# A position-bias table made first, key pages and sample queries ahead of the index scores, and a value tile amid the samples' scores

## What was changed

The bias products move from the score blocks to the very beginning, before the first projection. Their two inputs are loaded four times, into four groups of 32 partitions, right behind the first slab, and product h uses group h mod 4. VectorE makes the factors and, in place of ScalarE, copies the eight banks out, all before its split of the tokens; the staging area of the table moves to where the index scores will lie, so VectorE's scores wait until it has been written to DRAM. GpSimd issues 14 of the 32 page transfers after its second slab split and the rest after the third; ScalarE's splits 3 and 4 move into the first value slab. VectorE lays out the samples' queries before the scores. The first value tile goes between the samples' scores and their sums. The two small sample-bias steps move from score blocks 10 and 11 to 4 and 6.

```diff
--- before.py
+++ after.py
@@ -125,7 +125,8 @@
 
 
 INDEX_BLOCKS = [(j, k0) for j in range(TQ) for k0 in range(0, P * (j + 1), 512)]
-BIAS_STEPS = {**{2 + h: ("bias", h) for h in range(H)}, 10: ("sbias", 0), 11: ("sbias", 1)}
+PAGES_AHEAD = 14
+BIAS_STEPS = {4: ("sbias", 0), 6: ("sbias", 1)}
 
 
 def att_order():
@@ -164,14 +165,16 @@
                 b.add(("col", slab, m, n), by[m])
         b.last_of_slab[slab] = len(b.by) - 1
 
-    def token_rows(slab, by, first=1):
-        for t in range(first):
+    def token_rows(slab, by, first=1, ahead=None):
+        for t in range(first if ahead is None else ahead):
             b.add(("row", slab, t), by)
         b.add(("part", slab), by)
         for t in (first, TQ, *range(first + 1, TQ)):
             b.add(("row", slab, t), by)
         b.last_of_slab[slab] = len(b.by) - 1
 
+    for h in range(H):
+        b.add(("bias", h), "dve")
     cols(SL_QI)
     cols(SL_KI, (0,))
     for n, (j, k0) in enumerate(INDEX_BLOCKS):
@@ -183,10 +186,11 @@
             b.add(BIAS_STEPS[n], "act")
     for k in range(2):
         b.add(("sindex", k), "act")
+    b.add(("row", SL_V, 0), "act")
     for k in range(2):
         b.add(("sisum", k), "dve")
-    for s in (SL_V, SL_V + 1):
-        token_rows(s, "act")
+    token_rows(SL_V, "act", 1, 0)
+    token_rows(SL_V + 1, "act")
     for s in range(SL_Q, SL_RW + 7):
         cols(s)
     for kind, u in att_order():
@@ -536,8 +540,8 @@
         OHS = words(G0 + KT * TOK + 3 * P, NT, LS)
         RBI = words(G0 + KT * TOK + 3 * P + NT * LS, NT, H * NT)
         RBW = words(G0 + KT * TOK + 3 * P + NT * LS + NT * H * NT, H, P)
-        BST = words(G0, H, 3 * P)
-        assert H * 3 * P <= HP * TOK and KT * TOK + 3 * P + NT * LS + NT * H * NT + H * P <= IX0 - G0
+        BST = words(IX0, H, 3 * P)
+        assert H * 3 * P <= NIX and KT * TOK + 3 * P + NT * LS + NT * H * NT + H * P <= IX0 - G0
         KIP = words(G0 + HP * TOK, NB // 2, PAST)
         QIB = words(G0 + HP * TOK + NB // 2 * PAST, NB // 2, 2 * NT * IH)
         SRL = words(G0 + HP * TOK + NB // 2 * PAST + P, LS)
@@ -566,7 +570,7 @@
 
 
         consts_in = sem("consts_in")
-        tables_in = sem("tables_in")
+        tables_in, lookup_in = sem("tables_in"), sem("lookup_in")
         x_in = [sem(f"x_in{q}") for q in range(4)]
         x_hi, x_lo = sem("x_hi"), sem("x_lo")
         slab_in = [sem(f"slab_in{s}") for s in range(NSTAGE)]
@@ -2231,26 +2235,26 @@
                 sp.dma_start(STG[w % NSTAGE], i["slabs"][w]).then_inc(slab_in[w % NSTAGE], 16)
 
             load_slab(0)
+            for g in range(4):
+                sp.dma_start(RB[NBUCKET * g:NBUCKET * g + NBUCKET], i["rb"]).then_inc(lookup_in, 16)
+                sp.dma_start(OHT[NBUCKET * g:NBUCKET * g + NBUCKET], i["oht"]).then_inc(lookup_in, 16)
             for q in range(4):
                 sp.dma_start(XF[:, 2 * q:2 * q + 2, :], i["xt"][:, 2 * q:2 * q + 2, :]).then_inc(x_in[q], 16)
             load_slab(1)
             sp.dma_start(CON, i["consts"]).then_inc(consts_in, 16)
             sp.dma_start(PAR, i["params"]).then_inc(consts_in, 16)
-            sp.dma_start(RB[0:NBUCKET], i["rb"]).then_inc(consts_in, 16)
             sp.dma_start(PTB, i["page_table"]).then_inc(pt_in, 16)
-            sp.dma_start(OHT[0:NBUCKET], i["oht"]).then_inc(tables_in, 16)
             sp.dma_start(OHS[0:NBUCKET], i["ohs"]).then_inc(tables_in, 16)
             load_slab(2)
+            emptied(sp, ("bias", H - 1))
+            sp.dma_start(biasd, BST.rearrange("p a b -> p (a b)")).then_inc(bias_out, 16)
+            sp.wait_ge(bias_out, 16)
+            skew = bass.AP(biasd.tensor, biasd.offset + P - 1, [[3 * P * H - 1, P], [3 * P, H], [1, 2 * P]])
+            sp.dma_start(BIAS, skew).then_inc(bias_in, 16)
             load_slab(3)
             emptied(sp, ("col", SL_KI, 0, 2))
             sp.dma_start(o["kit"], KI[0:D, :]).then_inc(kit_out, 16)
             for w in range(4, SL_RW + 5):
-                if w == 6:
-                    emptied(sp, ("bias", H - 1))
-                    sp.dma_start(biasd, BST.rearrange("p a b -> p (a b)")).then_inc(bias_out, 16)
-                    sp.wait_ge(bias_out, 16)
-                    skew = bass.AP(biasd.tensor, biasd.offset + P - 1, [[3 * P * H - 1, P], [3 * P, H], [1, 2 * P]])
-                    sp.dma_start(BIAS, skew).then_inc(bias_in, 16)
                 if w == SL_RW + 1:
                     emptied(sp, ("row", SL_V + 1, TQ - 1))
                     sp.dma_start(o["v"][0:T].rearrange("(t p) n -> p t n", p=P), VT[:, 0:TQ, :]).then_inc(v_out, 16)
@@ -2292,7 +2296,8 @@
 
             def bias(h):
                 b = open_bank(pe, ("bias", h))
-                mm(b[:, 0:3 * P], RBW[0:NBUCKET, h, :], OHT[0:NBUCKET, :], True, True).then_inc(filled, 1)
+                g = slice(NBUCKET * (h % 4), NBUCKET * (h % 4) + NBUCKET)
+                mm(b[:, 0:3 * P], RBW[g, h, :], OHT[g, :], True, True).then_inc(filled, 1)
 
             def sbias(k):
                 k0, kn = ((0, PAST), (PAST, NS))[k]
@@ -2375,6 +2380,10 @@
                         if q == 3:
                             last.then_inc(filled, 1)
 
+            pe.wait_ge(lookup_in, 16 * 8)
+            pe.wait_ge(tables_ready, 1)
+            for h in range(H):
+                bias(h)
             first_cols(SL_QI)
             pe.wait_ge(slab_lo, SL_KI + 1)
             for n in range(3):
@@ -2389,7 +2398,7 @@
                     last = nc.tensor.transpose(b[0:tn, IH * t:IH * t + IH], WIT[D:D + IH, P * t:P * t + tn], IDN[D:D + IH, D:D + IH])
                 last.then_inc(filled, 1)
 
-            pe.wait_ge(consts_in, 48)
+            pe.wait_ge(consts_in, 32)
             emptied(pe, ("col", SL_KI, 0, 2))
             for n, (j, k0, kn) in enumerate(IJ):
                 for h in range(IH):
@@ -2399,10 +2408,10 @@
                     if (n, h) == WI_STEP:
                         index_weights()
                 if n == 2:
-                    pe.wait_ge(tables_in, 32)
+                    pe.wait_ge(tables_in, 16)
                     pe.wait_ge(tables_ready, 2)
                 if n in BIAS_STEPS:
-                    {"bias": bias, "sbias": sbias}[BIAS_STEPS[n][0]](BIAS_STEPS[n][1])
+                    sbias(BIAS_STEPS[n][1])
 
             pe.wait_ge(qib_ready, 8)
             pe.wait_ge(kip_in, 16 * NB * PG)
@@ -2412,13 +2421,14 @@
                     rhs = KIP[:, g, :] if k == 0 else KI[:, T:TOK]
                     last = mm(b[32 * g:32 * g + 32, 0:(PAST if k == 0 else NS)], QIB[:, g, :], rhs, True, True)
                 last.then_inc(filled, 1)
+            rows(SL_V, xl, xh, ts=(0,))
             pe.wait_ge(srl_weighted, 1)
             for k, (k0, kn) in enumerate(((0, PAST), (PAST, NS))):
                 b = open_bank(pe, ("sisum", k))
                 mm(b[0:NS, 0:kn], SELS, SRL[:, k0:k0 + kn], True, True).then_inc(filled, 1)
-            for w in (SL_V, SL_V + 1):
-                rows(w, xl, xh, ts=(0,))
-                token_rows(w, xl, xh, PARTV)
+            token_rows(SL_V, xl, xh, PARTV)
+            rows(SL_V + 1, xl, xh, ts=(0,))
+            token_rows(SL_V + 1, xl, xh, PARTV)
             for w in range(SL_Q, SL_RW + 7):
                 cols(w)
 
@@ -2474,10 +2484,6 @@
                 chain[0] += 1
                 ins.then_inc(act_chain, 1)
                 act.wait_ge(act_chain, chain[0])
-
-            def bias(h):
-                b = wait_job(act, ("bias", h))
-                act.activation(BST[:, h, :], b[:, 0:3 * P], ACT.Copy).then_inc(freed["act"], 1)
 
             def sbias(k):
                 k0, kn = ((0, PAST), (PAST, NS))[k]
@@ -2535,17 +2541,17 @@
                         b = wait_job(act, ("wi", 0))
                         act.activation(WI[0:NS, TQ, :], b[0:NS, IH * TQ:IH * (TQ + 1)], ACT.Copy)
                         act.activation(WI[:, 0:TQ, :], b[:, 0:IH * TQ].rearrange("p (t h) -> p t h", h=IH), ACT.Copy).then_inc(freed["act"], 1)
-                if nb == 1:
-                    split(3)
                 if nb in BIAS_STEPS:
-                    {"bias": bias, "sbias": sbias}[BIAS_STEPS[nb][0]](BIAS_STEPS[nb][1])
+                    sbias(BIAS_STEPS[nb][1])
             for k, (k0, kn) in enumerate(((0, PAST), (PAST, NS))):
                 b = wait_job(act, ("sindex", k))
                 act.activation(SRL[:, k0:k0 + kn], b[:, 0:kn], ACT.Relu, scale=D ** -0.5).then_inc(freed["act"], 1)
-            split(4)
-            split(5)
             for w in (SL_V, SL_V + 1):
                 for t in (0, "part", 1, TQ, *range(2, TQ)):
+                    if w == SL_V and t == "part":
+                        split(3)
+                    if w == SL_V and t == 2:
+                        split(4)
                     if t == "part":
                         b = wait_job(act, ("part", w))
                         if w > SL_V:
@@ -2556,7 +2562,8 @@
                     b = wait_job(act, ("row", w, t))
```

(43 more changed lines are left out.)

## The computation

```python
def dsa_attend(q, qi, wi, q_pos, k_all, v_all, ki_all, rel_bias, topk):
    L = k_all.shape[1]
    scores = jnp.einsum('bthd,bsd->bths', qi, ki_all) * IDX_DIM ** -0.5
    index = jnp.einsum('bth,bths->bts', wi, jax.nn.relu(scores)).astype(jnp.float32)
    visible = jnp.arange(L, dtype=jnp.int32)[None, :] <= q_pos[:, None]
    index = jnp.where(visible[None], index, -jnp.inf)
    _, sel = lax.top_k(index, topk)
    gather = jax.vmap(lambda rows, ids: rows[ids])
    k_sel = gather(k_all, sel)
    v_sel = gather(v_all, sel)
    dist = q_pos[None, :, None] - sel
    bias = jnp.moveaxis(rel_bias[t5_bucket(dist)], -1, 2).astype(jnp.float32)
    logits = jnp.einsum('bthd,btkhd->bthk', q, k_sel).astype(jnp.float32) * HEAD_DIM ** -0.5 + bias
    logits = jnp.where((dist >= 0)[:, :, None, :], logits, -jnp.inf)
    p = jax.nn.softmax(logits, axis=-1).astype(v_all.dtype)
    return jnp.einsum('bthk,btkhd->bthd', p, v_sel)
```

## Baseline

| | |
|---|---|
| Time, median of 3 | 1722.69 us (1720.02 to 1723.07) |
| Profiled execution | 1714.87 us, span 1713.0 us |
| Mean granted clock of TensorE | 0.963 |
| TensorE matmul busy | 1600.9 us (93%) |
| VectorE busy | 924.3 us (54%) |
| ScalarE busy | 667.6 us (39%) |
| GpSimd busy | 337.1 us (20%) |

### One profiled run, no edit

The page is one execution under the profiler, slowest core; times in us unless marked ns, Lnnn a source line. Parts: engine busy times, 40 slices in busy tenths (PEclk is TensorE's granted clock), DMA queues, the critical chain, the costliest instruction groups (busy, mean ns, idle before and its releaser), DMA issues.

```text
span 1713.0 us, 39982 instructions
## 1 busy us (share of the span) xinstructions
PE 1600.9 (93%) x17211; PEld 1158.1 (68%) x17211; DVE 924.3 (54%) x2144; ACT 667.6 (39%) x1153; POOL 337.1 (20%) x209
## 2 busy tenths in 40 slices
PE   6989999998998787989779999999999999999998
PEld 3457666665667565666558966666666666888887
DVE  3579999996768656777532954333333333000046
ACT  5643222214678545666553143333333333211110
POOL 1431111003220211121213022222222222111100
PEclk9789999999999788988999999999999999999999
DMA  6232122235530203010122222111111110511001
GB/s 223 72 120 101 50 67 76 76 100 183 157 93 21 69 16 113 23 38 6 52 94 97 107 70 75 50 50 50 50 50 50 50 50 30 200 50 51 26 26 78
DMA packets 50081, 126.69 MB, mean 74 GB/s; under 512 B 17234, under 2 KB 24050, under 8 KB 42066
## 3 DMA queue, kind: packets, MB, share of 16 engines
q1 hardware_dynamic: 48818, 123.08, 21.1%
q0 software_dynamic: 1088, 1.05, 0.2%
HBM read 100.34 MB, written 23.77 MB: 72 GB/s over the span
## 4 chain that ended last, share of the span: by engine, by line
PE 87%; ACT 5%; DVE 4%; issue 2%; SPq 1%; DMA 0%; DVEq 0%; ACTq 0%
PE bank L2290 83%; PE bank L2447 1%; PE bank L1027 1%; PE bank L972 1%; ACT L1401 0%; PE bank L1907 0%; DVE arena L1644 0%; SPq L779 0%; SPq L783 0%; ACT arena L2494 0%; ACT arena L2493 0%; DMA arena<-slabs 0%; DVE arena L2641 0%; ACT arena L2592 0%; DVE arena L2643 0%
## 5 line engine op out<-in xcount | busy, mean ns | idle before, releaser
L2290 PE MATMUL bank<-arena 64*64 64x64 f32 (+10 forms) x16504 | 1517.8, 287 | 101.1 <-ACT arena L1374 19.7
L2290 PEld LDWEIGHTS bank<-arena 128*128 128x128 f16 (+6 forms) x16504 | 1081.3, 123 | 535.6 <-issue 134.1
L2801 POOL TENSOR_TENSOR arena<-arena 128x2048 f16<-128x2048 f32 x53 | 215.8, 4072 | 790.4 <-ACT arena L2494 778.3
L2689 DVE TENSOR_SCALAR_CACHE_REDUCE arena<-arena 128x384 bf16<-128x384 f32 (+6 forms) x231 | 196.9, 917 | 1.2
L2493 ACT ACTIVATE arena<-arena 128x2048 f16<-128x2048 f32 x53 | 100.8, 1901 | 166.9 <-PE bank L2290 143.1
L2094 DVE TENSOR_SCALAR arena<-arena 128x1072 f32<-128x1072 f32 x22 | 26.5, 1204 | 172.7 <-issue 165.6
L2510 ACT ACTIVATE arena<-bank 128x352 f32<-128x352 f32 x72 | 33.3, 462 | 192.8 <-PE bank L2290 192.8
L1778 POOL TENSOR_TENSOR arena<-arena 128x512 f32<-128x512 f32 x40 | 54.6, 1372 | 259.8 <-PE bank L2290 128.3
L2494 ACT ACTIVATE arena<-arena 128x2048 f32<-128x2048 f32 x53 | 100.5, 1896 | 0.0
L2106 DVE SCALAR_TENSOR_TENSOR arena<-bank,arena 128x352 f32<-128x352 f32 (+1 forms) x66 | 33.5, 513 | 111.4 <-PE bank L2290 84.5
L2826 POOL TENSOR_TENSOR arena<-arena 128x512 f32<-128x512 f32 (+1 forms) x32 | 38.4, 1203 | 180.6 <-DVE arena L2758 110.4
(11 more groups left out here) (265 smaller groups left out, 1135.5 us busy)
## 6 DMA issues: line engine op xcount, KB each, us to landing
arena<-slabs SPq DMA_DIRECT2D x53, 1024.0 KB, 4.9
arena<-kcache SPq DMA_DIRECT2D x32, 256.0 KB, 3.0
arena<-vcache SPq DMA_DIRECT2D x32, 256.0 KB, 3.0
prw<-arena SPq DMA_DIRECT2D x42, 176.0 KB, 1.8
arena<-xt SPq DMA_DIRECT2D x4, 1056.0 KB, 10.4
x1d<-arena SPq DMA_DIRECT2D x8, 512.0 KB, 2.6
arena<-x1d SPq DMA_DIRECT2D x1, 4096.0 KB, 12.9
y<-arena SPq DMA_DIRECT2D x8, 512.0 KB, 2.6
```

Source lines behind the costliest of these rows:

```text
L2290: return nc.tensor.matmul(out, lhsT, rhs, start=start, stop=stop, skip_group_check=True)
L2689: last = dve.tensor_scalar(junk, a, s, None, op, ALU.add, accum_out=cnt[:, k:k + 1])
L2801: pool.tensor_tensor(WL[r].rearrange("p a b -> p (a b)"), STG[s], WH[r].rearrange("p a b -> p (a b)"), ALU.subtract).then_inc(slab_lo, 1)
```

## Timing with the edit

Run time went down by 0.71%.

The time fell from 1722.34 us to 1708.76 us (medians of 6 runs each), a ratio of 0.9929 with a 95% interval of 0.9915 to 0.9942. By the ratio the change takes off 12.2 us, about 0.7%; the two medians lie 13.6 us apart.

A forecast was written before the change was run, and what follows sets the result against it. The prediction took the begin of TensorE's unbroken stretch, the value rows, to bound the kernel. Gains of about 10.5 + 7.5 + 1.3 = 19 us, less a start likely 2 us later, net about 17 us: 1706 us, range 1699 to 1714.

The forecast's parts named there:

- the bias products as the largest gain: Index scores: removing eight bias products takes 10.5 us off TensorE's part of the chain, from 30.34 to about 20 us.
- the moved slab split as no further gain: Index scores: VectorE's some 30 us of work is then nearly the limit too, so moving the split adds nothing.
- the samples' queries and the value tile: Behind the scores: the 6.4 us query wait and about 1 us of relu go; the value tile covers about 1.3 us.
- the start: Before the first projection: bias products take about 3 us, VectorE makes table and copies; projection 0 to 4 us later, 2 likely.
- The feared stall of VectorE's copies behind GpSimd: At the start: table work and copies stall behind GpSimd's split; with slowing page transfers, some 1728 us; slower given 0.03.
- that all behind the scores moves along: From the value rows on, TensorE alone for 144 us: everything behind their begin should move along with it.

## Afterwards

### Why the prediction came out in its range, and which steps of it were wrong

**The main cause.** The change is faster because attention can start 13.4 us earlier (378.1 us against 391.4), and the time follows that start. Two parts of the change bring it, and only together: weight slab 3 is no longer split amid the index scores, and the samples' queries and a value tile no longer leave a gap behind the scores (the key pages went ahead with them and were not tried apart). With the slab splits moved alone in the old kernel the time was 0.9985 of before; with everything but that split moved it was 0.9986; with both it is 0.9929. Each part alone ends TensorE's projections 12 us earlier, but VectorE's threshold search, the other thing that attention waits for, then still ends at 383 us, and attention starts only 4 us earlier. Over all kernels measured, the time goes with attention's first transpose:

| Kernel | Scores last, us | Search begins | Search ends | Projections end | First transpose | Against before, us | Time against before, us |
|---|---|---|---|---|---|---|---|
| before | 46.2 | 108.4 | 382.1 | 390.2 | 391.4 | | |
| before, search 2 steps shorter | 46.3 | 108.5 | 368.9 | 390.3 | 391.6 | +0.1 | -1.9 |
| only the splits moved | 32.6 | 94.8 | 383.2 | 377.9 | 387.3 | -4.1 | -2.6 |
| change, split 3 back | 40.1 | 98.4 | 383.4 | 378.2 | 387.5 | -3.9 | -2.4 |
| change without bias part | 32.6 | 89.0 | 372.6 | 367.3 | 376.7 | -14.7 | -13.4 |
| whole change | 31.0 | 88.9 | 374.0 | 368.7 | 378.1 | -13.4 | -12.2 |
| change, GpSimd's splits short | 30.5 | 88.0 | 349.1 | 367.9 | 369.1 | -22.4 | -20.3 |
| change, search 2 steps shorter | 30.4 | 87.8 | 359.3 | 367.4 | 368.6 | -22.8 | -22.7 |

(Time against before is the ratio less one, times the median of before on that chip.)

**Wrong: the bias products as the largest gain.** The prediction took 10.5 us off TensorE's part of the scores for the eight bias products. With the bias left amid the scores and all else changed, the kernel took 1706.77 us, ratio 0.9922 (0.9897 to 0.9947) against 0.9929 for the whole change: with the split moved, that term is nil within the intervals. The prediction set aside the moved slab split as no further gain, because VectorE had some 30 us of work in the scores, and that was the term that mattered: moved alone in the old kernel, it took the scores from 46.2 to 32.6 us. In the old scores, ScalarE ran both passes of the split while VectorE waited 3.0 us for it, and VectorE then stood 3.88 us in a sum that takes 0.4, while GpSimd subtracted the slab. Some 3.5 of VectorE's 30 us were thus standing; without the split it works 27.4 us there. The chain of the old kernel, then that sum in VectorE's timeline:

```profile
57.43 1.90 ACT arena L2494
59.33 0.39 ACT arena L2532
...
59.82 3.88 DVE arena L2641
```

```profile
59.82 3.87 DVE L2641 TENSOR_SCALAR arena<-arena 128x384 f32<-128x384 f32 x1 [3.00 <-ACT arena L2532]
```

TensorE ran short of free banks and stood 1.5 us, and behind that its granted clock fell. Windows of the old kernel, then of the change without its bias part, then of the whole change (length, busy us and instructions of PE, PEld, DVE, ACT and POOL, then granted clock, DMA share, GB/s):

```profile
60.00:70.00 10.00, 8.46 (x19) 3.16 (x19) 9.65 (x11) 6.34 (x14) 7.82 (x9) 0.72 0.39 129
70.00:80.00 10.00, 10.00 (x29) 4.26 (x28) 6.13 (x12) 5.39 (x15) 4.47 (x9) 0.50 0.10 31
80.00:90.00 10.00, 10.00 (x31) 3.27 (x31) 6.26 (x12) 6.20 (x15) 4.36 (x10) 0.75 0.15 48
```

```profile
60.00:70.00 10.00, 10.00 (x48) 4.27 (x44) 9.32 (x16) 8.19 (x21) 3.98 (x8) 1.00 0.08 23
70.00:80.00 10.00, 10.00 (x32) 3.26 (x32) 9.34 (x16) 8.26 (x18) 0.00 (x0) 0.93 0.01 2
```

```profile
60.00:70.00 10.00, 10.00 (x38) 3.58 (x36) 8.96 (x17) 7.57 (x17) 4.20 (x9) 0.68 0.10 31
70.00:80.00 10.00, 10.00 (x60) 5.26 (x59) 9.47 (x16) 8.23 (x18) 0.49 (x1) 0.97 0.01 2
```

At 0.50, that is 1.2 of 2.4 GHz, TensorE was busy throughout while VectorE worked 6.1 us in 10, so TensorE was the limit of the scores, and the bias products, at 747 ns each over the whole of the old scores, were on the path. With the split away and the bias left in, the clock is 0.93 to 1.00 in the same windows and they cost 533 ns beside a VectorE that is nearly as full. So the price that the prediction read from their row was largely one of the low clock. Put back into the whole change, the split alone makes the scores 9.1 us longer; even then the rest of the change had shortened them from 46.2 to 40.1 us.

That the split lengthens the scores is shown; that it does so by lowering the clock is only in part. VectorE's 3.0 us of waiting and 3.5 us of standing make up 6.5 of the 13.6 us. The other 7 us are an estimate by difference, and they fall into the stretch behind, where the clock was 0.50 from 65 to 84 us. Why it fell stays open: in the old kernel it was 0.50 from 55 to 57 us too, ahead of the stall, and in the whole change from 64 to 70 us, with no split amid the scores and TensorE busy without a break since 54.6 us.

**Right: the samples' queries and the value tile.** About 9 us was counted for the waits behind the scores. From VectorE's last sum to the end of TensorE's projections 292.0 us passed before and 284.1 us after, 7.9 us less: waits of 6.4 and 1.3 us became one of 4.4, ahead of which the value tile is now done. To the begin of the search 10.2 us passed before and 4.3 us after. So the term is there nearly whole for TensorE, and at two thirds of its size for the search.

**Right: the start.** The first projection was to begin 0 to 4 us later, with about 3 us for the bias products; it began 0.5 us later, and the products took 2.9 us. The scores' first product came 1.6 us later (53.6 against 52.0 us), as the first projections took 35.3 us at a granted clock of 0.92 instead of 34.2 us at 1.00. The Trainium skill, TensorEngine Tiling (Array Packing), section Overview, gives up to 4 times for a contraction of at most 32 rows in separate row groups. The trace agrees: 2.9 us busy at a clock of 1.00, against 7.3 us in one row group amid the scores at 0.93 to 1.00, which is 2.5 times; the 10.5 us of the old kernel were taken at a lower clock. The feared stall of VectorE's copies behind GpSimd did not come: eight copies took 3.79 us beside the split of 10.01 to 14.09 us.

**Wrong: that all behind the scores moves along.** The projections end 21.5 us earlier, but VectorE's threshold search had ended only 8 us ahead of them. Attention's first transpose comes 4.1 us behind the end of the search where the search is what it waits for, so in the old kernel, where it came at 391.4 us, the search could have ended 5.2 us later than its 382.1 us and no more. It now begins 19.6 us earlier and ends 8.2 us earlier, as it lasts 11.4 us longer, and TensorE stands 9.4 us: attention gains 5.2 + 8.2 = 13.4 us. With two steps of the search left out the kernel gained another 10.5 us, and in the old kernel the same cut was worth nothing that could be measured (0.9989, 0.9977 to 1.0001).

**Why the search lasts longer.** GpSimd's slab splits of about 4.1 us each run beside it, and a VectorE operation that meets one can stand until it ends. With the splits cut to 64 of 2048 columns the search took 261.1 us, against 285.1 in the whole change and 273.7 before. Before, the first two splits in it, back to back at its start, cost only 2.0 us; after, GpSimd's timeline has two back to back where VectorE's small operations come:

```profile
135.84 8.12 POOL L2810 TENSOR_TENSOR arena<-arena 128x2048 f16<-128x2048 f32 x2 [18.42 <-ACT arena L2500]
157.40 4.07 POOL L2810 TENSOR_TENSOR arena<-arena 128x2048 f16<-128x2048 f32 x1 [13.44 <-ACT arena L2500]
```

VectorE's operations at 137.34, 139.99 and 157.47 us end with these splits, at 2.62, 4.01 and 4.04 us instead of 0.17. The Trainium skill, SBUF — State Buffer, section Who interferes with whom, says that a VectorE instruction with two SBUF inputs, or in a 2-port mode, contends with a GpSimd instruction that reads SBUF, that the later one is blocked, and that the form of `tensor_scalar` that also writes out its accumulator is excepted. The trace agrees for these operations (0.17 us alone, up to 4.04 us beside a split) and for the counting form with an accumulator, whose mean stayed at 1273 ns for 1024 columns before and after.

So the sum, 17 us, had a wrong largest term and missed two terms, the split (about 13.6 us of the scores) and the search (8.1 us given back). At the end of the projections the scores gave 15.2 us where 10.5 were counted, the waits behind them 7.9 where 9 were, and the start took 1.6 where 2 were: 21.5 us, of which the search let 13.4 through. The time, 1708.8 us, lay near the 1706 us forecast by luck: a gain that was not counted and a loss that was not counted roughly cancelled.

### What to carry to other kernels

Before a stage is priced by its largest row, look at the granted clock in it and at the stall that came before: here the row that looked costly (747 ns a product) had been timed largely in a stretch at a clock of 0.50, and it was the slab split ahead of that stretch that was worth 13.6 us. When work is brought forward on one engine, compare when each chain that the next stage waits for ends: VectorE's search had 5.2 us of slack, and all but those and the 8.2 us by which the search itself ended earlier was lost. A long loop of small VectorE operations beside GpSimd subtractions is as long as their meetings make it (261.1 us with the subtractions cut short, 273.7 to 288.4 us with them), so the order of the GpSimd work belongs in its price.

### What the runs showed of the hardware that was not expected

VectorE's loop falls into step with GpSimd's splits. In the whole change splits come every 21.48 us; a step of the search takes 6.69 us, and from about 200 us on every third comparison meets a split and stands some 1.4 us, so that 3 x 6.69 + 1.41 is again 21.48:

```profile
224.37 1.58 DVE arena L2718
...
245.84 1.59 DVE arena L2718
```

The granted clock behind the projections was lower in every version that reached attention earlier, even where TensorE stood no longer than before. With the search two steps shorter, TensorE idled 1.21 us, as in the old kernel, and yet this run and the old kernel (second fence) show:

```profile
368.00:374.00 6.00, 5.20 (x26) 3.41 (x26) 3.59 (x24) 3.49 (x16) 3.42 (x4) 0.62 0.72 204
374.00:388.00 14.00, 14.00 (x86) 5.15 (x84) 2.80 (x14) 1.57 (x7) 1.74 (x2) 0.55 0.37 156
```

```profile
391.00:396.00 5.00, 3.61 (x28) 2.30 (x28) 3.62 (x23) 3.46 (x17) 2.85 (x4) 1.00 0.73 201
396.00:404.00 8.00, 8.00 (x85) 3.40 (x84) 2.85 (x15) 1.46 (x8) 2.09 (x2) 1.00 0.72 298
```

The same 82 products took 13.70 us there and 7.92 us in the old kernel. Why the clock fell in one and not in the other stays open.
